# Attention matmuls gathered into fewer visits between the projection granules

### What does this kernel compute?

```python
# kind B, per head (8 heads)
s  = q @ k.T * scale + bias            # masked by chunks of 64
yB = softmax(s) @ v
# kind C, per head (4 heads): two maps
pr = softmax(q[c] @ k[c].T * scale + bias)         # c = 0, 1
out = (pr[0] - lam * pr[1]) @ v
yC = out * rsqrt(mean(out * out) + 1e-5) * subln_w * (1 - lam_init)
# the projection, which runs between and around them
p = rmsnorm(x) @ w_in                  # 2048 x 6400, in 100 granules
```

### What does the change do?

The granules are the same 100 in the same order; the pieces of attention stand elsewhere among them. Kind B is worked in pairs of heads: one visit holds the values of the last pair, the transposes of this one and the scores of the next, and four granules follow (three after the last pair). Kind C has one visit a head: values of the last head, transposes of the probabilities of this one, scores of the next and, two heads late, the transposes of the output; three granules follow. Before, a head had two visits: transposes in one, values and the scores of a later head in the other. The scores of heads 0 and 1 are now issued together ahead of the loop. Kind C has its scores in K[0] and K[1] for every head, where two sets took turns, and its transposed output in K[2]. ScalarE and VectorE follow the new order.

```diff
--- before.py
+++ after.py
@@ -729,7 +729,8 @@
                 act.wait_ge(s["yt_ps"], m + 1)
                 copy(yTr[:, 0, 0:4, m * P:(m + 1) * P], K[4 + m][:, :].rearrange("p (c n) -> p c n", c=4), s["yhi_done"])
             exps(0)
-            advance(1)
+            exps(1)
+            advance(2)
 
             def probs_copy(i):
                 act.wait_ge(s["pt_ps"], i + 1)
@@ -753,28 +754,34 @@
 
             def out_high_c(i):
                 act.wait_ge(s["oT_ps"], i + 1)
-                copy(backwards(yTr[:, 0, 8 + i, :]), K[5][:, SEQ:2 * SEQ].rearrange("p (m t) -> p m t", m=NM),
+                copy(backwards(yTr[:, 0, 8 + i, :]), K[2][:, 0:SEQ].rearrange("p (m t) -> p m t", m=NM),
                      s["yhi_done"])
 
-            for i in range(NBH):
-                exps(i + 1)
+            for p in range(NBH // 2):
+                for i in (2 * p, 2 * p + 1):
+                    probs_copy(i)
+                if p >= 1:
+                    out_high(p - 1)
                 advance(1)
-                probs_copy(i)
+                for i in (2 * p + 2, 2 * p + 3):
+                    if i <= NBH:
+                        exps(i)
+                advance(3 if i < NBH else 2)
+            for i in range(NCH + 1):
+                if i == 0:
+                    out_high(NBH // 2 - 1)
+                else:
+                    squares(i - 1)
+                if i < NCH:
+                    probs_copy(NBH + i)
                 advance(1)
-                if i % 2 == 1:
-                    out_high(i // 2)
-            for i in range(NCH):
-                advance(2)
                 if i + 1 < NCH:
                     exps(NBH + i + 1)
-                probs_copy(NBH + i)
-                if i >= 1:
-                    out_high_c(i - 1)
-                advance(1)
-                squares(i)
+                if i >= 2:
+                    out_high_c(i - 2)
+                advance(2 if i < NCH else 1)
+            out_high_c(NCH - 1)
             advance(1)
-            out_high_c(NCH - 1)
-            advance(2)
             advance(NG_IN - pos["pe"] + 3)
             act.wait_ge(s["dconv0"], 1)
             copy(yTr[:, 0, 12:14, :], Dq[:, 0, 1], s["yhi_done"])
@@ -1151,18 +1158,16 @@
                 ins.then_inc(s["y_ps"], 1)
                 granules(1)
             def scores(i):
-                if 2 <= i <= NBH:
-                    pe.wait_ge(s["sm_done"], sm_count(i - 1 if i == NBH else i - 2))
-                elif i > NBH:
+                if i >= NBH:
+                    pe.wait_ge(s["sm_done"], sm_count(i - 1))
+                elif i >= 2:
                     pe.wait_ge(s["sm_done"], sm_count(i - 2))
-                if i == NBH + 1:
-                    pe.wait_ge(s["pt_ev"], NBH)
                 for j in range(maps(i)):
                     if i < NBH:
                         b_, rows, c = K[i % 2], slice(HD * (i % 2), HD * (i % 2) + HD), i // 2
                         q_, kk_ = qB[rows, c, :], kB[rows, c, :]
                     else:
-                        b_, rows, c = K[2 * (i % 2) + j], slice(HD * j, HD * j + HD), i - NBH
+                        b_, rows, c = K[j], slice(HD * j, HD * j + HD), i - NBH
                         q_, kk_ = qC[rows, c, :], kC[rows, c, :]
                     MM(b_[:, 0:P], q_[:, 0:P], kk_[:, 0:P], start=True, stop=True)
                     ins = MM(b_[:, P:3 * P], q_[:, P:2 * P], kk_, start=True, stop=True)
@@ -1170,6 +1175,7 @@
 
             pe.wait_ge(s["gs_ev"], 4)
             scores(0)
+            scores(1)
             granules(2)
             pe.wait_ge(s["ynat_done"], 2)
             pe.wait_ge(s["s_ev"], 6)
@@ -1177,7 +1183,7 @@
                 for c in range(AT):
                     ins = T(K[4 + m][:, c * P:(c + 1) * P], Yn[:, m, 2 * c:2 * c + 2, :].rearrange("p a b -> p (a b)"))
                 ins.then_inc(s["yt_ps"], 1)
-            granules(1)
+            granules(2)
 
 
             def transpose_probs(i):
@@ -1206,7 +1212,10 @@
                     MM(o_[:, P:2 * P], v_[:, 1, :], pt[:, 2, :], start=False, stop=True).then_inc(s["o_ps"], 1)
                 else:
                     h = i - NBH
-                    pe.wait_ge(s["ylo_done"], YB + h)
+                    if h == 0:
+                        pe.wait_ge(s["ylo_done"], YB)
+                    else:
+                        pe.wait_ge(s["yc_done"], h)
                     v_ = vC[:, :, h * P:(h + 1) * P]
                     MM(K[5][:, 0:P], pt[:, 0, :], v_[:, 0, :], start=True, stop=True)
                     MM(K[5][:, P:2 * P], pt[:, 1, :], v_[:, 0, :], start=True, stop=False)
@@ -1214,28 +1223,34 @@
 
             def transpose_out(i):
                 pe.wait_ge(s["yc_done"], i + 1)
+                if i >= 1:
+                    pe.wait_ge(s["ylo_done"], YB + i)
                 for m in range(NM):
-                    ins = T(K[5][:, SEQ + m * P:SEQ + (m + 1) * P], yc[:, m, :])
+                    ins = T(K[2][:, m * P:(m + 1) * P], yc[:, m, :])
                 ins.then_inc(s["oT_ps"], 1)
 
-            for i in range(NBH):
-                scores(i + 1)
-                granules(1)
-                transpose_probs(i)
-                granules(1)
-                values(i)
-            for i in range(NCH):
+            for p in range(NBH // 2):
+                for i in (2 * p, 2 * p + 1):
+                    if p >= 1:
+                        values(i - 2)
+                    transpose_probs(i)
+                for i in (2 * p + 2, 2 * p + 3):
+                    if i <= NBH:
+                        scores(i)
+                granules(4 if i < NBH else 3)
+            for i in range(NCH + 1):
+                if i == 0:
+                    values(NBH - 2)
+                values(NBH + i - 1)
+                if i < NCH:
+                    transpose_probs(NBH + i)
                 if i + 1 < NCH:
                     scores(NBH + i + 1)
-                granules(2)
-                transpose_probs(NBH + i)
-                if i >= 1:
-                    transpose_out(i - 1)
-                granules(1)
-                values(NBH + i)
+                if i >= 2:
+                    transpose_out(i - 2)
+                granules(3 if i < NCH else 2)
+            transpose_out(NCH - 1)
             granules(1)
-            transpose_out(NCH - 1)
-            granules(2)
 
             def keep_clock(k):
 
@@ -1701,7 +1716,7 @@
                     if i < NBH:
                         b_, bias_ = K[i % 2], biasB[:, i, :]
                     else:
-                        b_, bias_ = K[2 * (i % 2) + j], biasC[:, i - NBH, :]
+                        b_, bias_ = K[j], biasC[:, i - NBH, :]
                     for m in range(NM):
                         lo, up = P * m, P * m + P * (m + 1)
                         step(V.tensor_tensor_reduce(EX[:, i % 2, j, lo:up], b_[:, lo:up], bias_[:, lo:up], 1.0, -3e38,
@@ -1761,6 +1776,7 @@
             softmax_in(0)
             split_lo(1)
             scale_gate(1)
+            softmax_in(1)
             split_lo(1)
             for m in range(NM):
                 v.wait_ge(s["yhi_done"], m + 1)
@@ -1768,7 +1784,8 @@
                         yTr[:, 0, 0:4, m * P:(m + 1) * P].bitcast(f32), ALU.subtract), s["ylo_done"])
             split_lo(1)
             normalise(0)
-            split_lo(2)
+            normalise(1)
+            split_lo(3)
 
             def out_low(p):
                 v.wait_ge(s["yhi_done"], 2 + p + 1)
@@ -1788,27 +1805,33 @@
 
             def out_low_c(i):
                 v.wait_ge(s["yhi_done"], YB + i + 1)
-                step(TT(backwards(yTr[:, 1, 8 + i, :]), K[5][:, SEQ:2 * SEQ].rearrange("p (m t) -> p m t", m=NM),
+                step(TT(backwards(yTr[:, 1, 8 + i, :]), K[2][:, 0:SEQ].rearrange("p (m t) -> p m t", m=NM),
                         backwards(yTr[:, 0, 8 + i, :].bitcast(f32)), ALU.subtract), s["ylo_done"])
 
-            for i in range(NBH):
-                softmax_in(i + 1)
+            for p in range(NBH // 2):
+                pair = [i for i in (2 * p + 2, 2 * p + 3) if i <= NBH]
+                for i in pair:
+                    softmax_in(i)
                 split_lo(1)
-                normalise(i + 1)
+                if p >= 1:
+                    out_low(p - 1)
                 split_lo(1)
-                if i % 2 == 1:
-                    out_low(i // 2)
-            for i in range(NCH):
+                for i in pair:
+                    normalise(i)
+                split_lo(2 if i < NBH else 1)
+            for i in range(NCH + 1):
                 if i + 1 < NCH:
                     softmax_in(NBH + i + 1)
-                split_lo(2)
-                if i >= 1:
-                    out_low_c(i - 1)
+                split_lo(1)
+                if i == 0:
+                    out_low(NBH // 2 - 1)
+                else:
+                    head_norm(i - 1)
+                if i >= 2:
+                    out_low_c(i - 2)
```

(4 more changed lines are left out.)

### Where does the old version spend its time?

One profiled execution on the slowest core, in us unless ns is written; L12 is line 12 of the kernel. 1 busy time (PEld: TensorE's weight loads), 2 busy tenths in 40 slices (PEclk: granted clock), 3 DMA queues, 4 the chain that ended last, 5 costly groups with the idle time before them and its releaser, 6 DMA issues.

```text
span 981.7 us, 18230 instructions
## 1 busy us (share of the span) xinstructions
PE 954.2 (97%) x8063; PEld 743.3 (76%) x8063; DVE 437.8 (45%) x694; ACT 283.1 (29%) x458; POOL 78.8 (8%) x85
## 2 busy tenths in 40 slices
PE   6999999999999999999999999999999999999994
PEld 6899999999999999988887656566665656566552
DVE  4658947444556567675433132241413222141314
ACT  6455543232336556545530010000101010000104
POOL 5010003223000000520000000000000000000002
PEclk9999999999999999999999999999999999999998
DMA  9785544224244444699987999999999999999993
GB/s 289 197 250 169 172 130 130 88 88 130 90 128 136 141 143 139 236 299 403 337 337 286 393 398 427 430 426 428 425 427 426 428 429 427 427 427 428 426 406 148
DMA packets 83121, 285.79 MB, mean 291 GB/s; under 512 B 3868, under 2 KB 55288, under 8 KB 69728
## 3 DMA queue, kind: packets, MB, share of 16 engines
q1 hardware_dynamic: 80896, 279.98, 73.8%
q0 software_dynamic: 1824, 4.04, 1.9%
q10 hardware_dynamic: 320, 0.57, 0.2%
HBM read 280.36 MB, written 4.22 MB: 290 GB/s over the span
## 4 chain that ended last, share of the span: by engine, by line
PE 88%; DVE 4%; ACT 3%; issue 2%; POOL 2%; DMA 1%; DVEq 0%; POOLq 0%; ACTq 0%
PE bank L954 23%; PE bank L1346 23%; PE bank L1368 10%; PE bank L1316 6%; PE bank L971 3%; PE bank L973 3%; PE bank L972 3%; PE bank L905 2%; PE bank L1326 2%; PE bank L1387 1%; PE bank L1327 1%; DVE ring_r L1549 1%; PE bank L1071 1%; PE bank L1243 1%; PE bank L1088 1%
## 5 line engine op out<-in xcount | busy, mean ns | idle before, releaser
L954 PE MATMUL bank<-xTr,hi 128*128 128x256 f32 x1344 | 249.2, 287 | 3.4 <-DVE ring_r L1549 3.2
L1346 PE MATMUL bank<-arena 128*64 128x256 f32 x2048 | 229.4, 381 | 0.3 <-DVE arena L1953 0.2
L1549 DVE TENSOR_TENSOR ring_r<-arena,hi 128x1024 fp32r<-128x1024 f32 x132 | 163.5, 1251 | 128.4 <-ACT hi L626 126.4
L954 PEld LDWEIGHTS bank<-xTr,hi 128*128 128x128 f32 x1344 | 208.8, 191 | 10.0 <-issue 4.5
L1346 PEld LDWEIGHTS bank<-arena 128*64 128x64 f32 x2048 | 145.9, 137 | 78.3 <-issue 10.4
L954 PE MATMUL bank<-xTr,ring_r 128*128 128x256 f32 x672 | 190.0, 283 | 0.0
L626 ACT ACTIVATE hi<-arena 128x1024 fp32r<-128x1024 f32 x132 | 138.8, 1062 | 106.6 <-PE bank L954 78.9
L954 PEld LDWEIGHTS bank<-xTr,ring_r 128*128 128x128 f32 x672 | 128.6, 191 | 0.0
L1368 PE MATMUL bank<-arena,const 128*64 128x512 f32 x448 | 100.8, 597 | 0.0
L1949 DVE TENSOR_TENSOR arena<-arena,bank 128x512 f32<-128x512 f32 x60 | 64.1, 1116 | 40.0 <-PE bank L1327 40.0
L1368 PEld LDWEIGHTS bank<-arena,const 128*64 128x64 f32 x448 | 30.3, 137 | 54.5 <-issue 52.0
(11 more groups left out here) (316 smaller groups left out, 951.3 us busy)
## 6 DMA issues: line engine op xcount, KB each, us to landing
arena<-in_expert_w_up SPq DMA_DIRECT2D x30, 2048.0 KB, 21.7
arena<-in_expert_w_gate SPq DMA_DIRECT2D x29, 2048.0 KB, 23.2
arena<-in_w_in SPq DMA_DIRECT2D x50, 1024.0 KB, 5.3
arena<-in_expert_w_down SPq DMA_DIRECT2D x24, 2048.0 KB, 21.9
arena<-in_w_out SPq DMA_DIRECT2D x16, 1024.0 KB, 7.4
arena<-in_expert_w_down SPq DMA_DIRECT2D x14, 1024.0 KB, 13.1
arena<-in_expert_w_gate SPq DMA_DIRECT2D x6, 1024.0 KB, 6.4
arena<-in_expert_w_up SPq DMA_DIRECT2D x4, 1024.0 KB, 9.3
```

The source lines that it names most:

```text
L954: ins = MM(PJ[n % 2][:, h * U:(h + 1) * U], a, b, start=h + q + tt + k == 0, stop=h == 1 and q == 3 and tt == 3 and k == 2)
L1346: ins = MM(bank[7 if last and st_ else 2 + st_][CAP * a:CAP * a + CAP, c // 2 * U:(c // 2 + 1) * U], xg[:, t, CAP * a:CAP * a + CAP], slot ...
L1549: TT(ring_r[:, n % 2, q, :], ring[:, n % 2, q, :], hi[:, g % NHI, :].bitcast(f32), ALU.subtract).then_inc(s["lo_done"], 1)
```

### How fast was the old version?

| | |
|---|---|
| median of 3 runs | 985.69 us (983.38 to 986.58) |
| profiled execution, its time | 983.93 us |
| profiled execution, its span | 981.7 us |
| TensorE busy | 954.2 us, 97% |
| VectorE busy | 437.8 us, 45% |
| ScalarE busy | 283.1 us, 29% |
| chain that ended last, TensorE's share | 88% |
| low part of one granule on VectorE, L1549 | 1251 ns |
| high part of one granule on ScalarE, L626 | 1062 ns |

### Faster or slower?

Change in run time: -0.46%.

The changed kernel took 980.47 us (median of 4 runs, 979.82 to 983.15) against 985.77 us for the kernel before (4 runs), a ratio of 0.9954 with a 95% interval from 0.9937 to 0.9970: 4.5 us faster, between 3.0 and 6.2 us.

What follows compares the result with a forecast made beforehand. The prediction took TensorE to bound the kernel (35.00 of 35.00 us busy in kind C). Saving 1.7 us at visit borders and giving 0.5 us back made 1.2 us less: 984.5 us, range 982.0 to 987.0.

Steps and rivals of the forecast that it cites:

- Nothing can be won but what TensorE pays for going from a granule to attention and back: On TensorE in the changed stretch, only the price of switching between granules and attention could be saved; 1.2 us net.
- no arithmetic goes away: On TensorE, the change removes no arithmetic and keeps the number of granules, so only switching costs could be saved.
- Going to and fro: Visits between granules fall from 28 to 12: about twelve at 0.08 us and four at 0.19 us saved, 1.7 us.
- What the longer visits give back: Inside longer visits TensorE changes between transposes and products more often: some six changes at up to 0.09 us, 0.5 us lost.
- The slack of VectorE: Kind C, scores to transposes: estimated 8 us fits 8.6 us; if short, TensorE waits some 1 us per visit, near 989.5 us.
- All of it lies on the path: What remains of TensorE's saving, 1.2 us, shortens the whole kernel, since the phases behind wait for TensorE too.
- its own two border terms: On TensorE, 1.7 us saved at borders between granules and attention, and 0.5 us given back inside the longer visits.

### Why was the prediction wrong?

**The main cause.** The forecast was 1.2 us less, and the kernel took 4.5 us less by the ratio of the times. It is faster because the scores of two heads of kind B now stand next to each other in TensorE's program. An even head is in partitions 0 to 63 and an odd head in 64 to 127, and two such matmuls of 64 rows run at once: two heads take 0.87 us where one head alone took 0.85 us. That is 3.35 us of the 3.61 us by which the changed stretch shrank, the time from the first mixer's transposes to the first matmul of the output projection (118.68 us before, 115.07 us after). The other terms nearly cancel. With this adjacency alone put into the kernel before for three pairs of heads, and its visits left as they were, the stretch fell by 2.50 us and the time by 0.30% (ratio 0.9970, 0.9959 to 0.9981). With the adjacency kept but all scores in one half of the rows, the two heads took 1.50 us and the changed kernel's time went back from 980.47 to 984.16 us, of which the trace accounts for 2.6 us. With all visits kept but the neighbours parted, the stretch was 117.96 us. The scores in it were 0.84 us shorter than in the kernel before, since head 1's still stood next to head 0's, ahead of the stretch, and all the rest together was 0.12 us longer. That kernel took 984.45 us, a ratio of 0.9992 (0.9983 to 1.0002), but about 1.0 us of it was lost behind the stretch, where its edit had also moved work by a granule.

**"Nothing can be won but what TensorE pays for going from a granule to attention and back": this step failed.** From "no arithmetic goes away" it put at nothing what two heads' matmuls save by running at once, and that was worth 3.35 us. It took the price of each piece of attention as given, and only counted the pieces' borders. The price of the scores depends on what stands beside them. The evidence was in the trace before: the two maps of a head of kind C, rows 0 to 63 and 64 to 127, took from 360.29 to 361.15, 0.86 us, with x4 in each row, and the one map of a head of kind B took 0.85 us with x2. The rows of the kernel before (the first two) and the granule behind them:

```profile
360.29 0.50 PE L1167 MATMUL bank<-arena 64*128 64x128 f32 x4
360.62 0.61 PE L1168 MATMUL bank<-arena 64*128 64x256 f32 x4
361.15 0.50 PE L954 MATMUL bank<-xTr,hi 128*128 128x256 f32 x2
```

Twice the work in the same time, in one kernel, was the row to stop at. It would have given 4 pairs at 0.84 us.

The Trainium skill, TensorEngine Tiling (Array Packing), Key Properties, says that tiles of the array operate independently and that different tiles can load weights and multiply in parallel. The trace agrees with the numbers above, 0.87 us for two heads in two halves against 1.50 us in one.

**Going to and fro: right.** The prediction had the visits of attention between granules shrink from 28 to 12 and 1.7 us saved at the borders. The trace has 1.98 us, and 0.29 us of that is one wait for ScalarE of the kernel before, which left 1.69 us for the borders.

**What the longer visits give back: mis-sized by more than four times.** The prediction put six changes between transposes and products inside the longer visits at up to 0.09 us each, 0.5 us. The transposes of the stretch grew by 2.26 us, from 4.57 to 6.83 (0.16 us of it are the first mixer's own eight, which took 0.79 us in one run with the same order and 0.95 us in another). The price was near and the count was not: the stretch after has 22 places where transposes and other attention matmuls meet, before it had none, and 2.1 us for 22 is 0.10 us each. Three transposes took 0.24 us between two granules and take 0.47 us between values (64 columns of the array) and values or scores (64 rows). Each change of shape next to them is seen in the timeline of TensorE's weight loads, as a pause in front of the first load for which the profile shows no wait. These rows are from the changed kernel, transposes after values and values after transposes, and last the transposes behind values of kind C, which have the full array as they do:

```profile
332.06 0.31 PEld L912 LDWEIGHTS bank<-const,arena 128*128 128x128 f32 x3 [0.17 <-issue]
332.54 0.19 PEld L1210 LDWEIGHTS bank<-arena 128*64 128x64 f32 x2 [0.17 <-issue]
...
370.35 0.36 PEld L912 LDWEIGHTS bank<-const,arena 128*128 128x128 f32 x3
```

Granule and transposes have both the full array of 128 by 128, so that the old place of the transposes had cost little. The two terms cancel: 1.98 us won at the borders and from the wait, 2.26 us lost inside. The kernel with the visits and with the neighbours parted shows the same, 8.54 us for the two together against 8.43 us before.

The same page and section of the Trainium skill, TensorEngine Tiling (Array Packing), Key Properties, says that a change of the tiling mode, not of the tile alone, drains TensorE. The pause of 0.17 us at these changes agrees with it, and so does the row at 370.35, with no change of shape and no pause. That the pause is such a drain is not shown.

**The slack of VectorE: right.** The prediction estimated that VectorE needs 8 us from the scores of a head of kind C to the end of its division, and has 8.6 us of granules and 0.7 us of values for it; it feared a wait of 1 us at each visit if that was short. This is VectorE's timeline in the changed kernel, first maximum, low part, scaling of another head's output and last division of a head:

```profile
382.56 0.29 DVE L1722 CUSTOM_DVE_ANT_0 arena<-bank,arena 128x128 f32<-128x128 f32 x1 [1.20 <-PE bank L1173]
...
384.57 1.22 DVE L1564 TENSOR_TENSOR ring_r<-arena,hi 128x1024 fp32r<-128x1024 f32 x1
...
386.81 0.74 DVE L1803 SCALAR_TENSOR_TENSOR arena<-bank,cst,subw 128x128 f32<-128x128 f32 x2 [0.93 <-DVE cst L1798]
...
389.62 0.49 DVE L1739 SCALAR_TENSOR_TENSOR arena<-arena,rinv 128x256 f32<-128x256 f32 x1
```

The division ended at 390.11 us, 7.6 us behind the start of the first maximum, and TensorE began the next transposes at 392.00 us, 1.9 us later. TensorE waited nowhere in the stretch.

**All of it lies on the path: right.** TensorE was busy 115.07 of 115.07 us in the stretch, and with the adjacency alone the trace and the times agree: 2.50 us less in the stretch, 3.0 us less by the ratio of the times (1.9 to 4.0).

Had the prediction taken its own two border terms as they were measured, it would have come to no gain at all (+0.3 us). What it lacked was the overlap, 3.35 us for the scores and 0.52 us for the values of heads 6 and 7. The second was not tried alone: with the two heads' values parted, in the same edit that parted the scores, the values of the stretch went back from 5.87 to 6.41 us; the values of an even head go to partitions 0 to 63 of the output and those of an odd head to 64 to 127, which fits two halves of the columns in the same way.

### What carries over to other kernels?

When a change only moves TensorE's work about, look at the shapes of the new neighbours before counting borders: matmuls of 64 rows in different halves of the partitions, one behind the other, cost as much as one of them (0.87 against 0.85 us), and a neighbour of another shape of the array costs some 0.1 us on each side even where nothing waits. Read the distances between starts, and compare rows that do double the work (x4 against x2) in the same time; TensorE was busy for over 99.7% of the stretch in all five kernels. Before work is gathered into longer visits, ask which two pieces become neighbours: putting just those together gave 2.50 of 3.61 us with six changed lines. Count the places where matmuls of different shape meet, and not the visits alone: there were 22 and not six. And read the whole trace of a kernel made to test one thing: in one of them a loop variable that the edit left at another value moved work by a granule, and 1.0 us was lost outside the stretch under test.

### What did the runs show of the hardware that was not expected?

- Two heads' scores in one half of the rows, next to each other, still cost 1.50 us and not 2 x 0.85 us, because the change of shape ahead and behind is paid once.
- Three full-array transposes of 128 by 128 cost 0.24 us between full-array matmuls and 0.47 us between matmuls of 64 columns or 64 rows, with no wait on any semaphore.
- The way back from scores of 64 rows to a granule has the longest pause in the weight loads, 0.33 us, while the row of TensorE itself counts as busy throughout. The row is from the timeline of the weight loads in the changed kernel, behind the scores of two heads:

```profile
334.69 0.30 PEld L961 LDWEIGHTS bank<-xTr,hi 128*128 128x128 f32 x2 [0.33 <-issue]
```
